# Longer-lived weight buffers, attention scores two heads at a time, exponents turned in the states' bank

**Trace summary.** The page is one execution under the profiler, slowest core; times in us unless marked ns, Lnnn a source line. Parts: engine busy times, 40 slices in busy tenths (PEclk is TensorE's granted clock), DMA queues, the critical chain, the costliest instruction groups (busy, mean ns, idle before and its releaser), DMA issues.

```text
span 800.7 us, 9550 instructions; the slowest of 8 cores (796.8 to 800.7 us)
## 1 busy us (share of the span) xinstructions
PE 739.6 (92%) x3321; PEld 477.1 (60%) x3321; DVE 636.8 (80%) x770; ACT 519.7 (65%) x630; POOL 0.2 (0%) x4
## 2 busy tenths in 40 slices
PE   4999999999999999999988999999999997987797
PEld 3677667788667777776544555555555554543343
DVE  4957477988766665448888999999999999987776
ACT  5845445553474553646788877777877777866664
POOL 0000000000000000000000000000000000000000
PEclk9999999999999999999999999999999999999999
DMA  8865443554453668999998999999999999999995
GB/s 260 299 168 195 156 154 126 157 204 158 166 177 119 211 203 265 350 325 292 341 300 283 323 337 334 333 331 333 331 335 328 336 328 342 331 327 327 345 325 186
DMA packets 60138, 215.04 MB, mean 269 GB/s; under 512 B 6974, under 2 KB 7102, under 8 KB 60024
## 3 DMA queue, kind: packets, MB, share of 16 engines
q1 hardware_dynamic: 58112, 210.92, 78.9%
q10 hardware_dynamic: 1978, 3.51, 1.9%
HBM read 213.14 MB, written 1.13 MB: 268 GB/s over the span
## 4 chain that ended last, share of the span: by engine, by line
PE 63%; DVE 13%; DMA 12%; issue 7%; ACT 4%; SPq 0%; DVEq 0%; ACTq 0%
PE ps L490 17%; PE ps L492 16%; PE ps L491 16%; DVE wlo L1115 8%; DMA raw<-w_all 7%; DMA late<-w_all 5%; PE ps L524 5%; PE ps L526 4%; ACT whi L821 2%; PE ps L592 2%; PE ps L678 1%; PE ps L707 1%; PE ps L785 1%; DVE work L1410 1%; PE ps L644 0%
## 5 line engine op out<-in xcount | busy, mean ns | idle before, releaser
L1115 DVE TENSOR_TENSOR wlo<-raw,whi 128x1024 fp32r<-128x1024 f32 x170 | 204.3, 1220 | 80.6 <-ACT whi L821 79.2
L821 ACT ACTIVATE whi<-raw 128x1024 fp32r<-128x1024 f32 x170 | 177.7, 1055 | 134.8 <-PE ps L492 120.8
L1115 DVE TENSOR_TENSOR wlo<-late,whi 128x1024 fp32r<-128x1024 f32 x148 | 176.0, 1219 | 21.7 <-ACT whi L821 20.6
L821 ACT ACTIVATE whi<-late 128x1024 fp32r<-128x1024 f32 x148 | 152.9, 1054 | 39.4 <-PE ps L492 26.4
L1115 DVE TENSOR_TENSOR wlo<-work,whi 128x1024 fp32r<-128x1024 f32 x75 | 90.9, 1220 | 25.8 <-ACT whi L821 25.4
L821 ACT ACTIVATE whi<-work 128x1024 fp32r<-128x1024 f32 x75 | 79.1, 1057 | 37.9 <-PE ps L492 28.3
L490 PE MATMUL ps<-whi,hhi 128*128 128x512 f32 (+3 forms) x256 | 101.8, 398 | 1.2 <-DVE work L1251 1.2
L492 PE MATMUL ps<-whi,hlo 128*128 128x512 f32 (+3 forms) x256 | 98.9, 386 | 0.0
L491 PE MATMUL ps<-wlo,hhi 128*128 128x512 f32 (+3 forms) x256 | 98.9, 386 | 0.0
L490 PE MATMUL ps<-whi,work_r 128*66 128x512 f32 x176 | 70.8, 402 | 16.1 <-DVE wlo L1115 15.4
L490 PE MATMUL ps<-hhi,whi 128*128 128x512 f32 x176 | 72.2, 410 | 13.4 <-DVE wlo L1115 13.2
(11 more groups left out here) (227 smaller groups left out, 917.0 us busy)
## 6 DMA issues: line engine op xcount, KB each, us to landing
raw<-w_all SPq DMA_DIRECT2D x170, 512.0 KB, 6.9
late<-w_all SPq DMA_DIRECT2D x148, 512.0 KB, 12.6
work<-w_all SPq DMA_DIRECT2D x75, 512.0 KB, 11.8
work<-xT SPq DMA_DIRECT2D x8, 512.0 KB, 14.5
work<-bias_rows ACTq DMA_DIRECT2D x16, 66.0 KB
bias_rows<-work ACTq DMA_DIRECT2D x1, 595.0 KB
work<-x_own ACTq DMA_DIRECT2D x1, 528.0 KB
late<-w_all SPq DMA_DIRECT2D x2, 256.0 KB, 18.6
```

What stands on the lines that cost most here:

```text
L821: A(whi[:, n % NW, :], raw_slot(n), ACT.Copy).then_inc(hi_ready, 1)
L1115: V.tensor_tensor(wlo[:, n % NW, :], raw_slot(n), whi[:, n % NW, :].bitcast(F32), ALU.subtract).then_inc(lo_ready, 1)
```

**Timings so far.**

| what | value |
|---|---|
| median of 3 runs | 803.66 us (803.01 to 803.83) |
| profiled execution, its own time | 802.54 us |
| span of its slowest core | 800.7 us |
| TensorE busy | 739.6 us (92%) |
| VectorE busy | 636.8 us (80%) |
| ScalarE busy | 519.7 us (65%) |
| weight queue (q1) | 210.92 MB, 78.9% of 16 engines' span |
| median from issue to landing | 6.9 us (raw), 12.6 us (late), 11.8 us (work) |

**Computes.**

```python
def reference(x, ...):                      # x: 1 x 512 x 2048, float32
    h = rmsnorm(x, norm_mix)
    proj = h @ w_in                         # z, xbc, dt, q, k, v, q_idx, k_idx, w_idx, sc_b, sc_c, sc_h
    y_ssd = ssd_mixer(z, xbc, dt_raw, ...)  # 16 heads x 64, states of 128, chunks of 128
    y_att = dsa_mixer(q, k, v, q_idx, k_idx, w_idx, ...)
    y_sc = sc_b * causal_dwconv(sc_c * sc_h, sc_conv_w)
    x = x + concatenate([y_ssd, y_att, y_sc]) @ w_out
    h2 = rmsnorm(x, norm_ffn)
    g = causal_dwconv(h2 @ ffn_w_gate, ffn_conv_w)          # 2048 x 5632
    return x + (silu(g) * (h2 @ ffn_w_up)) @ ffn_w_down     # 5632 x 2048

# dsa_mixer, per head (8 heads of 64), top 128 causal keys of each query:
#   logits = q @ k.T * 64**-0.5 + bias[distance];  p = softmax(logits);  y = p @ v
```

**Change tried.** Score, state and z buffers and one late buffer stay in use to the end instead of being given up at units 138, 117, 146 and at the first down unit. A new buffer "heads" comes into use at unit 132, where the turned exponents lay. Five late buffers are given up at the next gate group but one instead of the next. To make room, the data of the gated MLP move: gate and up results to `seg_t` and `gmat_t`, the taps' products to `cm`, the first part of the down input to `misc`, and the high part for up is read from the array that gate uses, without a copy of its own. The first two units of up 0 stand ahead of the last two of gate 0. Attention scores of two heads are issued back to back from the two row halves into banks 4 and 5; the exponents are turned in bank 6, which the states of the scan use too, instead of bank 5. Bank 5 goes to the second column of v. A semaphore (`wgt_ready`) goes, and some side work stands one unit later.

```diff
-UNITS += [(_kind, _j, _i) for _kind, _j, _n in GROUPS if _kind in ("gate", "up", "down") for _i in range(_n)]
+UNITS += [("gate", 0, i) for i in range(6)] + [("up", 0, 0), ("up", 0, 1), ("gate", 0, 6), ("gate", 0, 7)] + [("up", 0, i) for i in range(2, 8)]
+UNITS += [(_kind, _j, _i) for _kind, _j, _n in GROUPS if _kind in ("gate", "up", "down") and (_j or _kind == "down") for _i in range(_n)]
...
-        _b = [1, 0, 5, 4]
+        _b = [1, 5, 0, 4]
...
-FRESH += [(119, ("h", 5)), (120, ("h", 13)), (124, ("h", 6)), (125, ("h", 14)), (129, ("h", 7)), (130, ("h", 15))]
+FRESH += [(119, ("h", 5)), (120, ("h", 13)), (124, ("h", 6)), (125, ("h", 14)), (129, ("h", 7)), (130, ("h", 15)), (132, ("heads", 0))]
...
-UNTIL = {("bias", 0): 95, ("logit", 0): 95, ("state", 0): 117, ("score", 0): FIRST["up", 0], ("z", 0): FIRST["gate", 1], ("h", 13): FIRST["down", 0],
-         **{("h", 8 + i): FIRST["gate", 2 * i + 1] for i in range(5)}}
+UNTIL = {("bias", 0): 95, ("logit", 0): 95, **{("h", 8 + i): FIRST["gate", 2 * i + 2] for i in range(5)}}
...
-XSTATE = [44, 50, 56, 62, 66, 70, 74, 77]
+XSTATE = [44, 50, 56, 64, 68, 72, 74, 77]
...
-ATT = 53
+SCORES, LOGITS, EXPS = [53, 59, 63, 67], [54, 60, 64, 68], [55, 61, 65, 69]
+TURNED, KEPT = [57, 58, 62, 63, 66, 67, 70, 71], [58, 59, 63, 64, 67, 68, 71, 72]
...
+                if place == "heads":
+
+                    sy.wait_ge(att_pv, HEADS)
...
-                h = head_at(n, 3)
-                if h >= 0:
+                if n in TURNED:
+                    h = TURNED.index(n)
                     pe.wait_ge(att_exp, h + 1)
-                    pe.wait_ge(att_pt, h) if h else pe.wait_ge(c_scaled, 1)
+                    pe.wait_ge(state_ready, (3, 3, 4, 5)[h // 2])
+                    if h:
+                        pe.wait_ge(att_pt, h)
                     for c in range(NCH):
-                        ins = transpose(bank(5, c0=c * OWN, n=OWN), logit[:, h % 2, c * P:(c + 1) * P], OWN)
+                        ins = transpose(bank(6, c0=P + c * OWN, n=OWN), logit[:, h % 2, c * P:(c + 1) * P], OWN)
                     ins.then_inc(att_t, 1)
-                h = head_at(n, 0)
-                if h >= 0:
+                for h in pair_at(n, SCORES):
                     rows = slice(HD * (h % 2), HD * (h % 2) + HD)
-                    pe.wait_ge(att_log, h) if h else pe.wait_ge(qk_copied, 5)
-                    M(bank(4, OWN), qT[rows, h // 2, :], kT[rows, h // 2, :], start=True, stop=True).then_inc(att_s, 1)
+                    if h == 0:
+                        pe.wait_ge(qk_copied, 5)
+                        pe.wait_ge(c_scaled, 1)
+                    elif h % 2 == 0:
+                        pe.wait_ge(att_log, h)
+                    M(bank(4 + h % 2, OWN), qT[rows, h // 2, :], kT[rows, h // 2, :], start=True, stop=True).then_inc(att_s, 1)
...
+                    if 3 <= t < 6:
+                        pe.wait_ge(att_pt, 2 * t - 2)
...
-                    A(h2hi[:, 4 * g:4 * g + 4, :].rearrange("p j t -> p (j t)"), h2[:, g % 2, :, :].rearrange("p j t -> p (j t)"), ACT.Copy).then_inc(h2_hi, 1)
-                    A(h2pair[:, 4 * g:4 * g + 4, 0, :], h2[:, g % 2, :, HALO:], ACT.Copy)
+                    A(h2hi[:, 4 * g:4 * g + 4, :], h2[:, g % 2, :, :], ACT.Copy).then_inc(h2_hi, 1)
```

More of the change, by code:

```diff
@@ L135 @@
 FRESH += [(100, ("state", 0)), (104, ("h", 2)), (105, ("h", 10)), (106, ("z", 0)), (109, ("h", 3)), (110, ("h", 11)), (114, ("h", 4)), (115, ("h", 12))]
-FRESH += [(119, ("h", 5)), (120, ("h", 13)), (124, ("h", 6)), (125, ("h", 14)), (129, ("h", 7)), (130, ("h", 15))]
+FRESH += [(119, ("h", 5)), (120, ("h", 13)), (124, ("h", 6)), (125, ("h", 14)), (129, ("h", 7)), (130, ("h", 15)), (132, ("heads", 0))]
 NSLOT = len(FRESH)
 HOME = dict(FRESH)
-UNTIL = {("bias", 0): 95, ("logit", 0): 95, ("state", 0): 117, ("score", 0): FIRST["up", 0], ("z", 0): FIRST["gate", 1], ("h", 13): FIRST["down", 0],
-         **{("h", 8 + i): FIRST["gate", 2 * i + 1] for i in range(5)}}
-SIGNAL = {("state", 0): ("bias", 0), ("h", 7): ("logit", 0)}
+UNTIL = {("bias", 0): 95, ("logit", 0): 95, **{("h", 8 + i): FIRST["gate", 2 * i + 2] for i in range(5)}}
+SIGNAL = {("heads", 0): ("bias", 0), ("h", 7): ("logit", 0)}
 SLOT, TURN, BEFORE, LOADED = [], [], [], []
@@ L214, in hybrid_block @@
         rstd = sb("rstd", [P, T])
+        with ExitStack() as r:
+            misc_r = r.enter_context(nc.sbuf_tensor("misc_r", [P, T], F32R))
         misc = sb("misc", [P, T])
@@ L241, in wk, with flat @@
             return work[0:rows, at:at + n]
+        def flat(x):
+            return x[:, :, :].rearrange("p k t -> p (k t)")[:, 0:2 * COLS]
         R2 = 6160
@@ L288, in hybrid_block @@
         scu, sct = (wk(at, 4 * OWN).rearrange("p (t n) -> p t n", t=4) for at in (3344, 3608))
-        h2hi, h2lo = (work_r[:, at:at + KT * OWN].rearrange("p (k t) -> p k t", k=KT) for at in (3076, 4132))
+        h2both = work_r[:, 3076:3076 + KT * (OWN + OUT)].rearrange("p (k t) -> p k t", k=KT)
+        h2hi, h2lo = h2both[:, :, 0:OWN], work_r[:, R3 + 2048:R3 + 2048 + KT * OWN].rearrange("p (k t) -> p k t", k=KT)
         h2 = wk(5188, 8 * OWN).rearrange("p (s j t) -> p s j t", s=2, j=4)
[L292 to L296, removed]
+        gconv, gsilu = (wk(at, 4 * OUT).rearrange("p (j t) -> p j t", j=4) for at in (5716, R2 + 1024))
+        gtap = cm[:, 2:4, :].rearrange("p a (b t) -> p (a b) t", b=2)
+        x2, x2sq = wk(R3, D), rstd
+        fold_r = wk(R3 + 4128, OUT)
+        gtok, res = (flat(seg_t).rearrange("p (s n) -> p s n", s=2) for _ in range(2))
         act = rstd.rearrange("p (s j t) -> p s j t", s=2, j=4)
         down_sb = rstd[:, :]
-        utok = wk(R2 + 4360, 2 * COLS).rearrange("p (s n) -> p s n", s=2)
-        last_res = wk(R2 + 4360, COLS, OUT)
-        apair = late_r[:, KT:KT + FT // 4, :].rearrange("p r (a s t) -> p (r a) s t", a=4, s=2)
+        utok = flat(gmat_t).rearrange("p (s n) -> p s n", s=2)
+        last_res = utok[0:OUT, 0, :]
+        apair = [misc_r[:, :].rearrange("p (k s t) -> p k s t", k=4, s=2),
+                 late_r[:, KT:KT + FT // 4 - 1, :].rearrange("p r (a s t) -> p (r a) s t", a=4, s=2)]
         def sm(at, n, rows=P):
@@ L335, in pairs, with act_pair @@
             return y.rearrange("p t (r d) -> p t r d", r=2)
+        def act_pair(k, n=1):
+            x = apair[0][:, k:k + n] if k < 4 else apair[1][:, k - 4:k - 4 + n]
+            return x[:, 0] if n == 1 else x
         def across(col, n):
@@ L354, in hybrid_block @@
         sp_in, sp_exp, dt_ready = sem("sp_in"), sem("sp_exp"), sem("dt_ready")
-        sums_ready, sums_exp, wgt_ready = sem("sums_ready"), sem("sums_exp"), sem("wgt_ready")
+        sums_ready, sums_exp = sem("sums_ready"), sem("sums_exp")
         qi_tr, qi_copied, ki_copied = sem("qi_tr"), sem("qi_copied"), sem("ki_copied")
@@ L405, in wait_read, with pair_at @@
             eng.wait_ge(bank_read[BANKS[kind, j][c]], ORDINAL[kind, j][c] + 1)
-        def head_at(n, d):
-            return next((h for h in range(HEADS) if ATT + 2 * h + d == n), -1)
+        def pair_at(n, places):
+            return next(((2 * q, 2 * q + 1) for q in range(HEADS // 2) if places[q] == n), ())
         def done_before(n, d):
@@ L420, in raw_slot @@
                 return late[:, 2 * i:2 * i + 2, :].rearrange("p r c -> p (r c)")
-            return wk({"conv": i * U, "kt": R2 + 1288 + i * U, "score": R2, "bias": R3, "logit": R3 + U, "state": R2 + 3336, "z": R2 + 4360}[place], U)
+            return wk({"conv": i * U, "kt": R2 + 1288 + i * U, "score": R2, "bias": R3, "logit": R3 + U, "state": R2 + 3336, "z": R2 + 4360, "heads": R3 + 3104}[place], U)
         def store(sy, n):
@@ L492, in three, with pair @@
                 return M(dst, a_lo_, b_hi, start=False, stop=last)
+            def pair(kind, k):
+                return h2both[:, k, HALO:] if kind == "up" else act_pair(k).rearrange("p s t -> p (s t)")
             def pair_unit(n):
@@ L497, in pair_unit @@
                 s, b = n % NW, BANKS[kind, j][0]
-                pair, last_k = (h2pair, KT - 1) if kind == "up" else (apair, FT - 1)
+                last_k = KT - 1 if kind == "up" else FT - 1
                 if i == 0:
@@ L509, in pair_unit @@
                         k, w = 2 * i + kk, slice(kk * COLS, (kk + 1) * COLS)
-                        both = pair[:, k, :, :].rearrange("p s t -> p (s t)")
+                        both = pair(kind, k)
                         ins = three(bank(b, OUT), both[:, 0:OUT], both[:, OUT:2 * OUT], whi[:, s, w], wlo[:, s, w], False, k == last_k)
@@ L519, in pair_unit @@
                     w = slice(kk * COLS, (kk + 1) * COLS)
-                    both = pair[:, k, :, :].rearrange("p s t -> p (s t)")
+                    both = pair(kind, k)
                     if k == 0:
                         M(bank(b), both, whi[:, s, w], start=True, stop=False)
-                    ins = M(bank(b, OUT), pair[:, k, 0, :], wlo[:, s, w], start=False, stop=False)
```

(48 more changed lines are left out.)

**Effect.** The edit saved 1.1% of the run time.

| what | before | after |
|---|---|---|
| device time, median | 803.75 us (803.01 to 804.13) | 795.6 us (794.82 to 838.38) |
| ratio of after to before | | 0.989, 95% interval 0.9874 to 0.9907 |
| profiled execution, spans by core | 796.8 to 800.7 us | 787.2 to 793.4 us |
| TensorE busy (slowest core) | 739.6 us | 733.7 us |
| ScalarE busy | 519.7 us | 515.1 us |

The kernel became 8.1 us faster; 796.5 us had been forecast.

The account below looks back on a forecast made before the run. TensorE was taken to bound the kernel until about 360 us and weight transfers from 705 us to the end. 803.7 - 5 (buffers) - 2.5 (scores) = 796.2 us; predicted 796.5 us, range 791.5 to 801.5 us.

Parts of the forecast that it names:

- the end is set by the weight queue: From 705 us to the end the chain waits on weight transfers, 19.23, 18.55 and 20.77 us at a time among others.
- what it misses early is paid for at the end: Weight queue, filling from 310 us, must not pause before 705 us; its three main pauses add up to 5.0 us.
- five more buffers are worth 5 us: Weight queue: five 512 KB buffers, 1.57 us each, let 7.9 us be taken ahead; gaps cap it at about 6, counted 5.
- the gaps at 370 and 410 to 430 us: Queue share 0.85, 0.86 and 0.79 at 370, 410 and 420 us, where state, score and z buffers are given up; 5.0 us.
- the way to the slower side: State-exponent waits stall TensorE 1 us at eight heads; fifth buffer's attention-output wait keeps gaps; about 806 us; slower: 0.06.
- overlapping scores save TensorE 4.4 us: Attention scores: one head takes 1.1 us; if two heads overlap, four times 1.1 us go; counted 2.5 us net.
- 1.9 us of stalls: TensorE may stand some tenths of a microsecond eight times, from the states' shared bank and transposes following one unit behind copies.
- dropped copies on ScalarE: ScalarE copies dropped at 410 to 430 us: worth little, with no microseconds in the sum.

**Why the time was right and its main term wrong.**

The main cause of the gain is that TensorE gets through its work until 430 us about 9 us sooner, so that the weight queue, which is full from there to the end and sets it, has fetched more by then. The queue moves 332 to 333 GB/s from 430 us on in both kernels, and until then 222 GB/s before and 228.5 after (medians of the cores): 2.8 MB more, 8.4 us, where 8.1 us were measured. The near match is between medians of the cores and the time of the slowest one; on the slowest core the same sum gives 6.5 us of a span that fell by 7.3.

- **That the end is set by the weight queue, and that what it misses early is paid for at the end: right.** After 430 us its share is 0.99 to 1.01 in every kernel that was run, and in all of them the end of the chain of waits holds three to six weight transfers of some 20 us each. With only the overlap of the scores taken away, the queue had fetched 3 GB/s less until 430 us, worth 3.9 us, and the kernel took 4.0 us longer.
- **That five more buffers are worth 5 us: wrong, and this was the largest term.** With every buffer taken into use and given up as before, and everything else changed, the kernel took 801.24 us beside 801.51 us of the changed one (ratios 0.9896 and 0.9907, their difference open by 2.4 us). The step that failed took the gaps at 370 and 410 to 430 us as a lack of buffers alone. With TensorE earlier and all else as before in the buffers' table, the queue's share from 360 to 430 us is 0.96 already, where it had been 0.92, so about half of what the queue missed there was TensorE's lateness; with the buffers as before one gap remains (share 0.85 at 410 us), and the new buffer opens another ahead of it, as its load waits 6.1 us for the attention's last matmul and holds up the in-order queue. That wait had been named, as part of the way to the slower side, but had no price in the sum. Without that one buffer the time was no longer (ratio 0.9881, against 0.9907), so this buffer earned nothing that can be seen. The other kept buffers may be worth about 1 us (ratio 0.9881 with them, 0.9894 with the buffers as before), which isn't shown.
- **That overlapping scores save TensorE 4.4 us, less 1.9 us of stalls, 2.5 us net: right in the mechanism, the stalls sized too large.** TensorE's stretch from the first score to the scan's output went from 99.7 to 95.7 us on all cores, 4.0 us net. The stalls took 0.3 us of it and not 1.9: the exponents' sharing of a bank with the states costs one stop of 1.44 us, not some tenths at each head, and one of 1.18 us that was there before is gone. With one head at a time and the exponents turned where they were before, the kernel had a ratio of 0.9957 instead of 0.9907, 4.0 us; with only the overlap taken away 0.9956, the same. Each of these times is open by some 2 us, so within that all of it reached the end, although it lies 540 us ahead of it.
- **What the sum left out: 5 us of TensorE behind the scan.** The trace of before had most of it: stops of 1.12, 0.30, 0.85, 0.84 and 0.86 us in front of transposes that came before VectorE's scaling or addition was done, 4.0 us in all. In the changed kernel the transposes stand one unit later and these stops are gone. Put back alone they cost TensorE 2.7 us (59.4 us instead of 58.0 from the scan's output to the attention's last matmul, 65.3 instead of 64.0 from there to the first up group) and the kernel 1.4 us, with overlapping intervals; three of the stops then take 0.55 us instead of 0.85, so the shift isn't the whole of it. Another 2.3 us of the last stretch come with the dropped copies on ScalarE, which had been called worth little, and with steps of the MLP's norm that the change puts earlier, which hadn't been named. Of them 0.64 us are a wait for the norm's factor that is gone, which is the earlier norm steps; the rest are shorter waits for VectorE. That the dropped copies shorten those is likely, but no run separates it.

So 796.5 us was met by luck: a term that was not there (5 us of buffers) made up for one too small by 1.5 us and for shifts that had not been counted. The parts by ratios on one chip, 4.0 us of overlap, 1.4 us of later transposes, 2.4 us of dropped copies, moved steps and buffers together, sum to 7.8 us, of 7.5 us there; as each of them is open by 1.2 to 2.3 us, that they match so closely is chance too.

**What to carry to other kernels.**

When a queue is full to the end, ask what it has fetched when it fills up, and read each change by that: time saved on the compute engine can count in full, as the 4.0 us of the scores did here, if that engine's progress is what frees the buffers, however far ahead of the end it lies. A gap in a queue is not yet a lack of buffers; look first at the stops of the engine that frees them, since a transpose put one unit later may close part of it without memory. A buffer that is ready late makes every load behind it in an in-order queue wait too, 6.1 us here, so put it behind loads that can run, or leave it out.

**What was not expected of the hardware.**

- Two f32 score matmuls on the two row halves, into two banks, take 1.08 us together, one alone 1.07 us: the second is free. It depends on the pair being neighbours in TensorE's order; one unit apart, each costs its full time.
- With the longer-lived buffers a load takes longer from issue to landing (late, median: 12.6 us before, 18.1 us after; on the second chip 17.3 to 18.6 us with them and 12.9 to 15.4 us with the buffers as before), and the full queue moves no more for it: 332 to 333 GB/s on the first chip, 327 to 330 on the second. The same kernel differs by 5 to 6 us between the two chips, and most of that lies in the full stretch of the queue: an estimate from these rates, the 365 us behind 430 us at 329 instead of 333 GB/s are 4.4 us longer.
- The Trainium skill, DMA: Bandwidth & Descriptors, Specifications, gives about 358 GB/s as a core's limit to HBM; the mean of the full stretch of every run here stays below that, at 327 to 333 GB/s.
